# Expert ends with tile 0 summed first and one row added by TensorE, and both mixers with copies placed ahead of splits and convolution chunks

### Which function is being tuned?

```python
def first_block(x, ...):                 # 256 tokens, 1024 features, two layers
    for l in range(2):
        x = _layernorm(alpha * x + _mixing(x, ...), ...)          # attention, four kinds of heads
        x = _layernorm(alpha * x + _hier_moe(x, ...), ...)        # 16 experts, two a token
    return x

def _hier_moe(x, ...):
    ...
    ys = lax.map(expert_block, (xs, chunk_expert)).reshape(n_slots, d)
    ys = ys * slot_gate[:, None].astype(ys.dtype)
    return jax.ops.segment_sum(ys, slot_tok, num_segments=n_tok + 1)[:n_tok]

def sublayer(x, fn, g_pre, g_post, shift, scale, gate, weight):
    hmod = rms_norm(x, g_pre) * (1 + scale[:, None, :]) + shift[:, None, :]
    y = rms_norm(fn(hmod), g_post)
    return x + weight * gate[:, None, :] * y

# second block: feed-forward, mLSTM mixer, feed-forward; feed-forward, Mamba mixer, feed-forward
hs.reshape(B, S, ML_V) * norm_w * jax.nn.sigmoid(o)               # end of the mLSTM mixer, then @ w_out
xbc = jax.nn.silu(conv(xbc) + conv_b)                             # start of the Mamba mixer, four taps
y = y.reshape(B, S, MB_DI) * jax.nn.silu(z)                       # its gate, then norm and @ w_out
```

### What does the change do?

At the end of an expert layer, tile 0's two gathered rows are added first, with no split between them and tile 1's; the low part of layer 0's next weight piece is computed by GpSimd; the second gathered row of tile 1 is multiplied by a diagonal matrix of its gates on PE and accumulated into the bank that holds the combined experts. The weight loads behind the first piece of the next stage wait until the rows have arrived. In mLSTM the copies of the last o columns move ahead of a split. In Mamba the copies of the last projected unit move ahead of the scores and of a convolution chunk (ACT's tap behind a split), and the last chunk moves behind the first product with dt. At the ends of both mixers a split moves forward and tile 0's gating moves ahead of the last addition of tile 1.

```diff
@@ -315,6 +315,7 @@
         over_y = kv_all[:, 512:1024]
         mix = proj_all[:, 0:512].rearrange("p (f t n) -> p f t n", f=2, t=NT)
         mix_other = proj_all[:, 512:1024].rearrange("p (f t n) -> p f t n", f=2, t=NT)
+        second_gate = feat_all[:, 6912:7040]
         mixT = feat_all[:, 6400:6912].rearrange("p (f t n) -> p f t n", f=2, t=NT)
         y_rows = [proj_all[:, 2048 * k:2048 * (k + 1)].rearrange("p (t n) -> p t n", t=NT) for k in range(2)]
         rope64 = sb("rope64", [P, NT, 64])
@@ -1233,6 +1234,11 @@
             last.then_inc(ada_added, 1)
             t.add(ada=1)
 
+        def rows_fetched_sync(sp, l):
+
+            for tt in range(NT):
+                sp.wait_ge(y_back[tt], 32 * (l + 1))
+
         def stage_sync(sp, t, w1, w3, w2):
             up_sync(sp, t, w1, 512)
             up_sync(sp, t, w3, 512)
@@ -1276,8 +1282,11 @@
         STAGE = tuple(dict(raw=6, piece=6, mlp=1).get(n, 0) for n in TALLIES)
 
 
-        def mlp_sync(sp, t, n, w1, w3, w2, w1r, w3r, w2r):
-            up_sync(sp, t, w1(0), 512)
+        def mlp_sync(sp, t, n, w1, w3, w2, w1r, w3r, w2r, behind_rows=False):
+            load_piece(sp, t, blocks_of(w1(0)[0:KH * P, :]))
+            if behind_rows:
+                rows_fetched_sync(sp, L - 1)
+            load_piece(sp, t, blocks_of(w1(0)[KH * P:D, :]))
             up_sync(sp, t, w3(0), 512)
             t.add(mlp=1, piece=3)
             with t.loop(sp, n - 1, STAGE) as i:
@@ -1347,6 +1356,8 @@
 
 
 
+
+        handed = {}
 
         def expert_sync(sp, t, l):
 
@@ -1376,6 +1387,7 @@
             t.add(fixed=E)
             t.add(group=3, gathered=12, block=N_BLOCKS, even=DIRECT // 2, odd=DIRECT // 2, chunk=6 * N_OVER, ada=6, over=N_OVER)
             sp.wait_ge(up_done, t.fixed.at())
+            handed[l] = (t.raw.count % RAW, t.piece.count % SPLIT, t.piece.at(1))
 
 
 
@@ -1466,6 +1478,10 @@
                                             bass.IndirectOffsetOnAxis(ap=y_row[:, k, tt:tt + 1], axis=0),
                                             bounds_check=(DIRECT + N_OVER) * 64 - 1, oob_is_err=False).then_inc(y_back[tt], 16)
             if l + 1 < L:
+                slot, part, high = handed[l]
+                pool.wait_ge(hi_ready, high)
+                nc.gpsimd.tensor_tensor(w_lo[:, part, :], ring[:, slot, :], w_hi[:, part, :].bitcast(F32),
+                                        ALU.subtract).then_inc(raw_used, 1)
                 for tt in range(NT):
                     root_pool(pool, 1, tt)
             else:
@@ -1590,8 +1606,8 @@
                     for nh in range(2):
                         s = slice(64 * nh, 64 * nh + 64)
                         last = nc.tensor.matmul(ps[:, MIX_BANKS[2 * tt + nh], :], mixT[s, k, tt, :], moe_y[s, f % 2, :],
-                                                start=(k == 0), stop=(k == 1))
-                    if k == 1:
+                                                start=(k == 0), stop=(k == 1 and tt == 0))
+                    if k == 1 and tt == 0:
                         last.then_inc(combined, 1)
 
             pe.wait_ge(ada_added, t.ada.at(1))
@@ -1631,7 +1647,15 @@
             pe.wait_ge(y_moved, t.fixed.at())
             pe.wait_ge(over_y_moved, t.over.at())
 
-        def expert_scalar(act, t):
+        def last_row_tensor(pe, l):
+
+            pe.wait_ge(y_back[1], 32 * (l + 1))
+            for nh in range(2):
+                last = nc.tensor.matmul(ps[:, MIX_BANKS[2 + nh], :], second_gate,
+                                        y_rows[1][:, 1, nh * 512:(nh + 1) * 512], start=False, stop=True)
+            last.then_inc(combined, 1)
+
+        def expert_scalar(act, t, l):
             for _ in GROUPS:
                 n = 64 * N_OVER if _ == 2 else 512
                 for i in range(4):
@@ -1684,6 +1708,8 @@
                 store(f)
                 if closes:
                     over_store(f // 2)
+                if f == DIRECT:
+                    assert handed[l] == (t.raw.count % RAW, t.piece.count % SPLIT, t.piece.at(1))
                 if f >= DIRECT:
                     split_scalar(act, t)
             t.add(block=N_BLOCKS, even=DIRECT // 2, odd=DIRECT // 2, fixed=E, chunk=6 * N_OVER, over=N_OVER)
@@ -1762,6 +1788,7 @@
                     for tt in range(NT):
                         TS(twice(mix[:, k, tt, :]), at_, ROW_OF(1, 0, tt), first[:, tt, :], ALU.is_equal, ALU.mult)
                         TS(twice(mix_other[:, k, tt, :]), at_, ROW_OF(1, 1, tt), second[:, tt, :], ALU.is_equal, ALU.mult)
+                TS(second_gate, ident[:, :], second[:, 1, :], None, ALU.mult)
                 dve.drain()
                 TT(proj_all[:, 0:512], proj_all[:, 0:512], proj_all[:, 512:1024], ALU.add).then_inc(mix_ready, 1)
 
@@ -1798,13 +1825,11 @@
                     nc.vector.memset(proj_all[:, 0:4096], 0.0).then_inc(rows_cleared, 1)
             t.add(block=N_BLOCKS, even=DIRECT // 2, odd=DIRECT // 2, fixed=E, chunk=6 * N_OVER, over=N_OVER)
 
-            def both_rows(tt):
-                dve.drain()
-                dve.wait_ge(y_back[tt], t.block.at(0, 32, N_BLOCKS))
-                for k, weight in enumerate((first, second)):
-                    if k == 1:
-                        dve.drain()
-                    STT(Y[:, tt, :], y_rows[k][:, tt, :], weight[:, tt, :], Y[:, tt, :], ALU.mult, ALU.add)
+            def add_row(tt, k):
+                dve.drain()
+                if k == 0:
+                    dve.wait_ge(y_back[tt], t.block.at(0, 32, N_BLOCKS))
+                STT(Y[:, tt, :], y_rows[k][:, tt, :], (first, second)[k][:, tt, :], Y[:, tt, :], ALU.mult, ALU.add)
 
             def add_combined(tt):
 
@@ -1813,16 +1838,18 @@
                 b = MIX_BANKS[2 * tt]
                 TT(Y[:, tt, :], ps[:, b:b + 2, :].rearrange("p b n -> p (b n)"), Y[:, tt, :], ALU.add)
 
-            both_rows(0)
-            split_vector(dve, t)
-            both_rows(1)
+            add_row(0, 0)
+            add_row(0, 1)
             add_combined(0)
             means_of_tile_vector(dve, 0)
             normed_vector(dve, t, 0, True)
             if l + 1 < L:
+                add_row(1, 0)
                 add_combined(1)
                 turned_x_vector(dve, t, 0, 0, X_BANKS)
                 turned_x_vector(dve, t, 0, 1, X_BANKS)
+                dve.wait_ge(raw_used, t.raw.at(RAW + 1))
+                t.ahead += 1
                 split_vector(dve, t)
                 means_of_tile_vector(dve, 1)
                 normed_vector(dve, t, 1, True)
@@ -1831,8 +1858,10 @@
             else:
                 dve.wait_ge(scale_loaded, 32)
                 scaled_vector(dve, 0)
+                split_vector(dve, t)
+                shifted_vector(dve, 0, 0)
+                add_row(1, 0)
                 add_combined(1)
-                shifted_vector(dve, 0, 0)
                 means_of_tile_vector(dve, 1)
                 turned_x_vector(dve, t, 0, 0, X_BANKS)
                 turned_x_vector(dve, t, 0, 1, X_BANKS)
@@ -1866,6 +1895,8 @@
                         i = ADA_UNITS.index(unit - 2)
                         ada_sync(sp, t, l, i, i + 1)
                     load_piece(sp, t, blocks_of(piece))
+                    if unit == 0 and l > 0:
+                        rows_fetched_sync(sp, l - 1)
                     unit += 1
                 t.add(proj=1)
             w = A["w_out"][l]
@@ -2764,6 +2795,7 @@
             route_tensor(pe, t, l)
             expert_tensor(pe, t)
             layer_norm_tensor(pe, t, l, LN2G, 2)
+            last_row_tensor(pe, l)
 
         def first_layer_scalar(act, t, l):
             attention_prepare_scalar(act, t, l)
@@ -2771,7 +2803,7 @@
             attention_finish_scalar(act, t, l)
             layer_norm_scalar(act, t, 1)
             route_scalar(act, t)
-            expert_scalar(act, t)
+            expert_scalar(act, t, l)
             layer_norm_scalar(act, t, 2)
 
         def first_layer_vector(dve, t, l):
@@ -2892,10 +2924,10 @@
                 turned_x_scalar(act, t, tt, X_BANKS)
 
         def mixer_end_scalar(act, t, n, added):
+            split_scalar(act, t)
             for tt in range(NT):
                 act.wait_ge(added, 15 + tt)
                 squares_scalar(act, Y, tt, tt)
-            split_scalar(act, t)
             act.wait_ge(x_new, 2 * n + 1)
             squares_scalar(act, X, 0, 2)
             split_scalar(act, t)
@@ -2909,14 +2941,19 @@
             dve.wait_ge(post_loaded, 16 * (n + 1))
             nc.vector.tensor_tensor(carried[:, tt, :], Y[:, tt, :], post, ALU.mult)
 
-        def mixer_end_vector(dve, t, n):
+        def mixer_end_vector(dve, t, n, last_addition, split_already):
             gated_vector(dve, n, 0)
+            last_addition()
             added_vector(dve, n, 0)
             dve.wait_ge(scale_loaded, 32 * (n + 2))
             scaled_vector(dve, 0)
-            split_vector(dve, t)
-            shifted_vector(dve, n + 1, 0)
-            gated_vector(dve, n, 1)
```

(38 more changed lines are left out.)

### What does the profiler show before the change?

One profiled execution on the slowest core, in us unless ns is written; L12 is line 12 of the kernel. 1 busy time (PEld: TensorE's weight loads), 2 busy tenths in 40 slices (PEclk: granted clock), 3 DMA queues, 4 the chain that ended last, 5 costly groups with the idle time before them and its releaser, 6 DMA issues.

```text
span 2330.3 us, 30489 instructions
## 1 busy us (share of the span) xinstructions
PE 2158.1 (93%) x12326; PEld 1558.1 (67%) x12326; DVE 1118.7 (48%) x1555; ACT 816.6 (35%) x1101; POOL 186.5 (8%) x215
## 2 busy tenths in 40 slices
PE   7888899998889889999889999799999999898998
PEld 5675454433667544444379978589989987676997
DVE  4566630012655662002254564745554568676454
ACT  3344210001234411000134444443444445584333
POOL 1000111111000011322100000100000000001000
PEclk9999899999989989999989999799999999998999
DMA  6738779999454779999945554355655554324563
GB/s 227 242 125 277 257 311 414 409 402 359 162 200 147 254 284 386 414 413 417 365 150 198 182 171 144 102 190 186 219 169 189 189 174 163 109 91 143 174 198 127
DMA packets 211096, 543.76 MB, mean 233 GB/s; under 512 B 24104, under 2 KB 39400, under 8 KB 185500
## 3 DMA queue, kind: packets, MB, share of 16 engines
q1 hardware_dynamic: 186368, 507.74, 60.3%
q0 software_dynamic: 17328, 22.22, 2.8%
q10 hardware_dynamic: 7280, 12.13, 1.4%
HBM read 611.92 MB, written 12.21 MB: 268 GB/s over the span
## 4 chain that ended last, share of the span: by engine, by line
PE 57%; DVE 5%; ACT 4%; DMA 2%; issue 2%; DVEq 1%; POOL 0%; ACTq 0%; POOLq 0%; SPq 0%
PE ps L590 14%; PE ps L591 14%; PE ps L592 14%; PE ps L1514 4%; PE ps L1537 2%; PE ps L1550 2%; ACT w_hi L561 1%; DVE w_lo L568 1%; PE ps L1499 1%; PE ps L1572 1%; PE ps L1216 1%; DMA proj<-in_w 1%; DVE temp L3894 1%; ACT heads L3834 0%; DVEq L3893 0%
## 5 line engine op out<-in xcount | busy, mean ns | idle before, releaser
L568 DVE TENSOR_TENSOR w_lo<-ring,w_hi 128x2048 fp32r<-128x2048 f32 (+3 forms) x216 | 475.2, 2200 | 438.3 <-ACT w_hi L561 420.9
L561 ACT CAST w_hi<-ring 128x2048 fp32r<-128x2048 f32 (+3 forms) x216 | 396.0, 1833 | 558.4 <-PE ps L592 519.6
L590 PE MATMUL ps<-XTh,w_hi 128*128 128x256 f32 x1160 | 323.9, 279 | 0.0
L592 PE MATMUL ps<-XTh,w_lo 128*128 128x256 f32 x1160 | 323.5, 279 | 0.0
L591 PE MATMUL ps<-XTl,w_hi 128*128 128x256 f32 x1160 | 323.5, 279 | 0.0
L590 PE MATMUL ps<-w_hi,XTh 128*128 128x512 f32 (+3 forms) x656 | 270.5, 412 | 33.3 <-DVE XTl L1004 20.3
L591 PE MATMUL ps<-w_lo,XTh 128*128 128x512 f32 (+3 forms) x656 | 263.1, 401 | 0.0
L592 PE MATMUL ps<-w_hi,XTl 128*128 128x512 f32 (+3 forms) x656 | 262.6, 400 | 0.0
L591 PEld LDWEIGHTS ps<-XTl,w_hi 128*128 128x128 f32 x1160 | 217.3, 187 | 1.2
L590 PEld LDWEIGHTS ps<-XTh,w_hi 128*128 128x128 f32 x1160 | 217.3, 187 | 1.1
L592 PEld LDWEIGHTS ps<-XTh,w_lo 128*128 128x128 f32 x1160 | 217.3, 187 | 0.2
(11 more groups left out here) (543 smaller groups left out, 3151.4 us busy)
## 6 DMA issues: line engine op xcount, KB each, us to landing
moe_w<-in_w SPq DMA_DIRECT2D x144, 1024.0 KB, 9.7
ring<-in_ffn_w SPq DMA_DIRECT2D x132, 1024.0 KB, 5.1
ring<-in_ada_w SPq DMA_DIRECT2D x72, 1024.0 KB, 6.3
proj<-in_w SPq DMA_DIRECT2D x48, 1024.0 KB
ring<-in_w_in SPq DMA_DIRECT2D x24, 1024.0 KB, 6.1
ring<-in_mb_w_in SPq DMA_DIRECT2D x20, 1024.0 KB, 5.1
ring<-in_ml_w_in SPq DMA_DIRECT2D x12, 1024.0 KB, 5.3
ring<-in_w_out SPq DMA_DIRECT2D x8, 1024.0 KB, 5.3
```

Of the source, the lines that this page charges most:

```text
L561: nc.scalar.copy(w_hi[:, i, 0:n], ring[:, j, 0:n]).then_inc(hi_ready, 1)
L568: nc.vector.tensor_tensor(w_lo[:, i, 0:n], ring[:, j, 0:n], w_hi[:, i, 0:n].bitcast(F32), ALU.subtract).then_inc(raw_used, 1)
L590: nc.tensor.matmul(out, sh, mh, start=start, stop=False)
L592: return nc.tensor.matmul(out, sl, mh, start=False, stop=stop)
```

### How long did it take before?

| what | before |
|---|---|
| time, median of 3 runs | 2334.39 us |
| profiled execution, its own time | 2332.14 us |
| profiled execution, span | 2330.3 us |
| mean granted TensorE clock | 0.963 of full speed |
| PE busy / DVE busy / ACT busy | 2158.1 / 1118.7 / 816.6 us |
| granted clock, 571 to 600 us (end of layer 0's experts) | 0.76 |
| granted clock, 1150 to 1186 us (end of layer 1's experts) | 0.76 |
| granted clock, 1440 to 1500 us (second half of mLSTM) | 0.89 |
| granted clock, 1972 to 2032 us (start of Mamba's recurrence) | 0.91 |
| DVE idle for the gathered rows, both layers | 14.9 us |

### Faster or slower?

Faster: a run takes 0.77% less time than it did.

| what | before | after |
|---|---|---|
| time, median of 4 runs each | 2331.76 us (2327.03 to 2334.84) | 2311.43 us (2309.29 to 2313.83) |
| ratio of the runs | 1 | 0.9923, 95% interval 0.9906 to 0.9941 |
| span of the profiled execution | 2330.3 us | 2307.5 us |
| mean granted TensorE clock | 0.963 | 0.967 |
| PE busy | 2158.1 us | 2157.1 us |

The account below looks back on a forecast made before the run. The prediction took PE to bound the kernel, with gains only where PE waits for other engines; its terms summed to 21.5 us, less 2 us for returning waits, giving 2315 us, 8 in 10 between 2307 and 2325 us.

Parts of the forecast that it names:

- Mamba's start: Start of Mamba's recurrence: PE's waits of 5.3 us (copy) and 2.5 us (scores) go, fuller clock gives 1 us; 8.5 us.
- The end of layer 1's experts: Layer 1's expert end: 3 us of PE's 13.9 us wait goes, two thirds of it from earlier rows.
- The end of layer 0's experts: Layer 0's expert end: 3.6 us from split and row additions leaving DVE's chain, 1 us more from earlier rows; 4.5 us.
- The middle of mLSTM: mLSTM: PE's wait of 3.7 us for the o columns goes, DVE's later chain takes some back; 3 us.
- The mixer ends: Ends of the two mixers: gating and norm of tile 0 start one addition earlier; 1 us and 1.5 us.
- The 2 us taken off for new waits: Whole kernel: 2 us subtracted from the summed gains for waits that come back in other places.
- strongest threat: Expert ends: GpSimd slows DVE, held loads stall PE; new mixer waits; 2343 us, chance of slower by over 0.3% 0.02.

### Why the time came out as it did

The kernel became 20.3 us faster (2331.76 to 2311.43 us, ratio 0.9923), and 19.4 us were forecast from the time then known, so the total was right. Two of its terms were off by 3 to 4 us in opposite directions, so that the total came out as well as it did is in part luck.

The main cause is the new order at the start of Mamba's recurrence, about half of the gain: alone it made the kernel 0.9947 of its time, and with it alone put back the rest of the change did as well. In the trace it is 12.8 us of PE's time. VectorE copied the second tile of the last projected unit only after a convolution chunk of 6.11 us, and PE stood 5.25 us for it, then 2.49 us for the second scores behind a further chunk, then 1.04 us for a split. All of that is off PE's path now.

- **Mamba's start was under-sized: 8.5 us forecast, 12.8 us measured.** The step took 5.3 and 2.5 us of waits and 1 us of clock (8.8 us, put down as 8.5 us). It left out the wait of 1.04 us for the split behind them. And PE's clock was low behind both waits: behind the 5.25 us wait the granted clock was 0.70 for 6.5 us, which is 2.0 us, and behind the 2.49 us wait 0.84 for 11 us, which is 1.8 us; both stretches ran at 1.00 once the waits were gone, so the clock gave 3.8 us and not 1. Waits and clock together are 12.6 us of the 12.8 us. With VectorE's copy moved alone, PE gained 7.3 us at that place for a wait of 5.3 us, and lost 0.9 us of it again at the waits behind. How low the clock falls differs from execution to execution: beside a second trace with the old order, where it was 0.80 over 6 us behind the first wait, the new order gains 12.3 us.
- **The end of layer 1's experts was wrong: 3 us forecast, -0.4 us measured.** The step gave a third of its 3 us to the new order on VectorE and two thirds to gathered rows that come sooner because the weight loads are held back. The order gave about its part: without the hold, PE's first product of tile 0 came 1.4 us sooner than in the kernel before. That is what is left of 4.0 us at tile 0's norm after 2.6 us that the step had not counted: tile 1's row addition and combined sum now stand ahead of tile 0's turned copies. The earlier rows are what failed. They did come 2.7 us sooner. But the order on ScalarE was left out of the reckoning: its copy of the held weight piece stands ahead of the squares of tile 0, so that engine stood 12.29 us in that copy and VectorE waited 4.25 us for the norm. Without the hold the rows came 2.3 us later and PE's first product of tile 0 was 2.1 us sooner. What it costs depends on when the held piece lands: with the hold kept, and Mamba's start put back, the same wait was 2.17 us and PE was as early as without the hold. In both of these traces the lead of 1.4 us was down to 0.1 us at 1200 us, as the granted clock fell once more there (without the hold 0.72 over 6 us, against 1.00 before). So in no trace was this place worth the 3 us.
- **The end of layer 0's experts: 4.5 us forecast, 3.6 us measured.** The 3.6 us for the split and the row additions that left VectorE's chain agree with the measured gain. The extra 1 us from earlier rows was not there: GpSimd's subtraction of a weight piece ran beside the first additions, and the pair took 6.04 us where it takes 2.64 us alone. Without the hold the rows came 3.2 us later, the pair took 2.82 us, and PE began at the same moment. With Mamba's start put back, the pair began 0.5 us later than in the changed kernel, took 5.55 us, and ended the same 2.44 us behind GpSimd's end. The Trainium skill, in "SBUF — State Buffer", section "SBUF: two separate sides", says that a VectorE operation with two SBUF inputs and a GpSimd operation that reads SBUF lock each other out for a whole instruction. By that rule the additions would have to wait for GpSimd's end, and both traces agree: the pair, 2.64 us long when alone, ended 2.44 us after it.
- **The middle of mLSTM: 3 us forecast, 2.6 us measured.** The wait of 3.7 us for the o columns went, and with the low clock behind it (0.58 over 4 us) that gave 5.3 us; two new waits, 0.45 us for VectorE's sums and 2.42 us for a split, gave 2.7 us back. The step said that VectorE would take some back; it does.
- **The mixer ends: 1 and 1.5 us forecast, 2.2 and 2.3 us measured.** At the end of mLSTM the mechanism gave its 1.0 us up to the transposes, and another 1.2 us came from the products behind them, where the clock was 0.89 and not 0.75 in 10 us. How much of that the change owns isn't settled: the step was there in each trace that holds the change, between 0.7 and 1.4 us. At the end of Mamba, where the split also left the stretch between tile 0's norm and tile 1's gate, 1.5 us came up to the transposes and 0.7 us at the first product.
- **The 2 us taken off for new waits** were meant for no place in particular. Two new waits that no term had counted lie at the end of layer 1's experts: VectorE's 4.25 us for the norm and the 2.6 us more that PE waited for tile 0's turned copies.

The forecast named as its strongest threat that GpSimd's subtraction slows VectorE and that the held loads leave PE waiting for weights behind both expert ends, with 2343 us as the end. The first happened, at 3.4 us. The second did not happen as it was put: it was ScalarE that waited 12.29 us for the held weights in layer 1, and PE waited through the norm. Each ate a gain and no more.

### What carries over to other kernels?

- Price a wait of TensorE with what follows it. Here 5.25 us of idle time cost 7.3 us beside one trace and 6.9 us beside another, since the products behind it ran below full clock; the granted clock of the stretch behind the wait says how much there is to have.
- Before a load is held back to let another go first, list every engine that touches the held data and see what stands behind it in that engine's program. Here the sooner rows were paid for by squares that never needed the held piece.
- When work is moved off the way to one result, see what it now stands ahead of. Here two additions of 2.5 us left the way to tile 0's norm and came to stand ahead of tile 0's turned copies, for which TensorE then waited 2.6 us longer.
- When a subtraction or a copy goes to GpSimd to relieve VectorE, place it where VectorE isn't at work on two operands in SBUF, or it only moves the time.

### What did the runs show of the hardware?

- A GpSimd subtraction of 128x2048 took 4.52 us, against 2.28 us on VectorE. A VectorE addition of 128x1024 with two SBUF operands, begun 0.9 us after it, took 4.68 us instead of 1.28 us. Two such additions ended 2.44 us behind the subtraction's end in two traces, in which they began 0.9 and 1.4 us after its start.
- The clock of TensorE varies from one execution to another where the program is the same. One stretch of Mamba's input projection had a granted clock of 0.66 over 10 us before and 0.54 after, and 6 us inside the recurrence 1.00 before and 0.72 after, with PE fully busy in all of these windows. Three traces whose programs are the same up to there reached the end of layer 1's experts at 1151.5, 1150.6 and 1147.5 us. Differences below some 4 us in this kernel are not to be read from two spans, only from the place itself.
